# New order of page loads, cache copies, weight roundings and gates, and another bank for the new v rows, in a two-layer trunk

**Trace summary.** The page is one execution under the profiler, slowest core; times in us unless marked ns, Lnnn a source line. Parts: engine busy times, 40 slices in busy tenths (PEclk is TensorE's granted clock), DMA queues, the critical chain, the costliest instruction groups (busy, mean ns, idle before and its releaser), DMA issues.

```text
span 796.1 us, 16921 instructions
## 1 busy us (share of the span) xinstructions
PE 758.9 (95%) x6302; PEld 710.1 (89%) x6302; DVE 558.3 (70%) x996; ACT 408.7 (51%) x815; POOL 123.1 (15%) x210
## 2 busy tenths in 40 slices
PE   8999879999999999999999978799999999999994
PEld 7996878889889999999779977689988999999993
DVE  4474569998679675656764686599886886766675
ACT  5542346676465544344345453576755564444453
POOL 2334431100123200000600143100000000000033
PEclk9999999999999999999999999899999999999997
DMA  8987666633777755655447796545239456655631
GB/s 324 280 285 263 219 188 217 212 107 106 239 268 240 248 180 177 180 183 170 147 140 217 260 297 210 179 134 196 97 103 336 115 179 186 184 176 176 183 130 55
DMA packets 42618, 154.94 MB, mean 195 GB/s; under 512 B 6448, under 2 KB 7472, under 8 KB 41904
## 3 DMA queue, kind: packets, MB, share of 16 engines
q1 hardware_dynamic: 33952, 115.55, 46.0%
q0 software_dynamic: 8592, 38.37, 14.4%
HBM read 145.77 MB, written 13.34 MB: 200 GB/s over the span
## 4 chain that ended last, share of the span: by engine, by line
PE 85%; DVE 7%; issue 3%; DMA 2%; ACT 2%; SPq 1%; ACTq 0%; DVEq 0%
PE bank L712 22%; PE bank L713 22%; PE bank L714 22%; PE bank L730 3%; PE bank L931 3%; DMA ring<-weights_dram 2%; DVE w_lo L1273 2%; PE bank L875 1%; PE bank L723 1%; PE bank L881 1%; PE bank L972 1%; PE bank L886 1%; PE bank L911 1%; ACT w_hi L1074 1%; PE bank L923 1%
## 5 line engine op out<-in xcount | busy, mean ns | idle before, releaser
L1273 DVE TENSOR_TENSOR w_lo<-ring,w_hi 128x1024 fp32r<-128x1024 f32 x202 | 248.0, 1228 | 156.8 <-ACT w_hi L1074 153.0
L712 PE MATMUL bank<-x_hi,w_hi 128*128 128x264 f32 x1208 | 352.6, 292 | 2.3 <-DVE w_lo L1273 2.3
L714 PE MATMUL bank<-x_lo,w_hi 128*128 128x264 f32 x1208 | 344.1, 285 | 0.0
L713 PE MATMUL bank<-x_hi,w_lo 128*128 128x264 f32 x1208 | 344.1, 285 | 0.0
L1074 ACT ACTIVATE w_hi<-ring 128x1024 fp32r<-128x1024 f32 x202 | 213.3, 1057 | 56.9 <-DMA ring<-weights_dram 29.1
L712 PEld LDWEIGHTS bank<-x_hi,w_hi 128*128 128x128 f32 x1208 | 229.5, 190 | 6.6 <-issue 3.3
L713 PEld LDWEIGHTS bank<-x_hi,w_lo 128*128 128x128 f32 x1208 | 229.7, 190 | 0.5
L714 PEld LDWEIGHTS bank<-x_lo,w_hi 128*128 128x128 f32 x1208 | 228.5, 189 | 0.0
L712 PE MATMUL bank<-h_rounded,w_hi 128*128 128x264 f32 x352 | 100.4, 285 | 0.2
L713 PE MATMUL bank<-h_rounded,w_lo 128*128 128x264 f32 x352 | 100.2, 285 | 0.0
L1126 ACT ACTIVATE h<-bank 128x264 f32<-128x264 f32 x88 | 34.6, 393 | 88.6 <-PE bank L714 81.9
(11 more groups left out here) (269 smaller groups left out, 1044.4 us busy)
## 6 DMA issues: line engine op xcount, KB each, us to landing
ring<-weights_dram SPq DMA_DIRECT2D x208, 512.0 KB, 3.8
cache_a<-kcmp_dram POOLq DMA_DIRECT2D x32, 128.0 KB, 3.6
cache_b<-vcmp_dram POOLq DMA_DIRECT2D x32, 128.0 KB, 3.7
cache_a<-ksel_dram POOLq DMA_DIRECT2D x32, 128.0 KB, 4.8
cache_b<-vsel_dram POOLq DMA_DIRECT2D x32, 128.0 KB, 2.8
cache_a<-kwin_dram POOLq DMA_DIRECT2D x2, 2048.0 KB, 11.4
cache_b<-vwin_dram POOLq DMA_DIRECT2D x2, 2048.0 KB, 8.9
kv_dram<-h POOLq DMA_DIRECT2D x2, 1056.0 KB, 6.8
```

Source lines behind the costliest of these rows:

```text
L712: pe.matmul(out, w_high[:, k0 + k, :], high, start=(k == 0), stop=False)
L713: pe.matmul(out, w_rest[:, k0 + k, :], high, start=False, stop=False)
L714: ins = pe.matmul(out, w_high[:, k0 + k, :], rest, start=False, stop=(k == kn - 1))
L1273: dve.tensor_tensor(w_lo[:, slot % RING], ring[:, slot % RING], w_hi[:, d % HI_RING].bitcast(F32), ALU.subtract).then_inc(w_lo_ready, 1)
```

**Timings so far.**

| what | before |
|---|---|
| median of 3 runs | 798.6 us (798.07 to 798.69) |
| the profiled execution: its time, its span | 797.73 us, 796.1 us |
| TensorE matmul busy | 758.9 us (95%) |
| TensorE weight load busy | 710.1 us (89%) |
| VectorE busy | 558.3 us (70%) |
| ScalarE busy | 408.7 us (51%) |
| GpSimd busy | 123.1 us (15%) |
| mean granted TensorE clock | 0.984 of full speed |
| DMA | 154.94 MB, 195 GB/s over the span |

**Computes.**

```python
def compress(k, pe, wc):          # chunks of 16 rows, windows of 32: two halves, own weights each
    ...
    return sum(jnp.einsum('bcsgh,she->bcge', chunks[:, r:r + n_cmp] + pe_r[r], w_r[r])
               for r in range(reps))

def nsa_block(blk, kc, vc, kc_end, ksb, vsb, cover):
    ...
    s_c = jnp.einsum('bqgrh,bcgh->bqgrc', qg, kc) * scale          # compressed keys
    p_c = masked_softmax(s_c, vis_c[None, :, None, None, :])
    o_c = jnp.einsum('bqgrc,bcgh->bqgrh', p_c.astype(vc.dtype), vc)
    ...
    s_s = jnp.einsum('bqgrh,bgqkh->bqgrk', qg, ks) * scale         # selected blocks of 64
    p_s = masked_softmax(s_s, m_s[:, :, :, None, :])
    ...
    s_w = jnp.einsum('bqgrh,bkgh->bqgrk', qg, kw) * scale          # sliding window of 512
    p_w = masked_softmax(s_w, m_w[None, :, None, None, :])
    ...
    o = g[..., 0:1] * o_c + g[..., 1:2] * o_s + g[..., 2:3] * o_w

def trunk_layer(x, pos0, hist, w_in, ...):
    h = jnp.einsum('btd,de->bte', x, w_in)
    (pu, pz, cb, cc, cx, cz, q, kc, vc, ks, vs, kw, vw, ng, az, mg) = jnp.split(h, offs, axis=-1)
    y_a = pool_mixer(pu, pool_hist, pos0, pool_w, pool_scale) * jax.nn.silu(pz)
    hc = cc * cx
    y_b = cb * short_conv(hc, conv_hist, conv_w) * jax.nn.silu(cz)
    gates = jax.nn.sigmoid(ng).reshape(bn, t, N_HEADS, 3)
    y_c, nsa_state = nsa_mixer(...)
    y_c = y_c * jax.nn.silu(az)
    g_a, g_b, g_c = jnp.split(jax.nn.sigmoid(mg), 3, axis=-1)
    merged = (g_a * jnp.einsum('btc,cd->btd', y_a, proj_a)
              + g_b * jnp.einsum('btc,cd->btd', y_b, proj_b)
              + g_c * jnp.einsum('btc,cd->btd', y_c, proj_c))
    y = jnp.einsum('btd,de->bte', merged, w_out)
    out = layer_norm(ALPHA * x + y, ln_g, ln_b)
    ...

def reference(...):               # two layers; the prompt has no history, the sample has pages and states
    ...
```

**Change tried.** Five things change place; nothing is computed otherwise. The loads of the selected pages wait for the first pair's score maxima, and the store of the value tiles and the value pages follow them in GpSimd's program. The two copies of the window caches lose their waits and move from the heads to after the next layer's page loads. The gates step goes from after tile 20 to after tile 17, both counted from 0, ahead of `rope 4`. The weight that was prepared at the tile behind a compress step is prepared at the compress step. The transposed new v rows go through bank OT and no longer through SB. In layer 0 two of the next layer's `pre_k` taps move ahead of the mean.

```diff
--- before.py
+++ after.py
@@ -97,7 +97,7 @@
     {13: [("cmp_k", 0)], 14: [("cmp_v", 0)], 16: [("cmp_sum", 0)], 17: [("cmp_rope", 0)], 18: [("cmp_sum", 1)]})
 AFTER_PLACE = {
     8: [("cmp_swap", 0)], 9: [("rope", 0)], 10: [("cmp_swap", 1)], 11: [("rope", 1)], 13: [("rope", 2)],
-    15: [("rope", 3)], 17: [("rope", 4)], 18: [("k_split", 0)], 19: [("rope", 5)], 20: [("gates", 0)],
+    15: [("rope", 3)], 17: [("gates", 0), ("rope", 4)], 18: [("k_split", 0)], 19: [("rope", 5)], 
     21: [("cmp_scores", 0)], 22: [("cmp_vrows", 0), ("q_split", 0), ("cmp_back", 0)],
     23: [("v_rows", 0), ("v_rows", 1), ("v_new_in", 0)], 24: [("cmp_soft", 0), ("v_new", 0)]}
 
@@ -156,8 +156,8 @@
         order += [("out", i)] + AFTER_OUT.get(i, [])
     if l == DEPTH - 1:
         return order + [("mean", 0), ("square", 6), ("square", 7), ("norm", 0)]
-    order += [("pre_k", 0), ("mean", 0), ("pre_k", 1), ("square", 6), ("square", 7)]
-    order += [("pre_k", t) for t in range(2, KT8)] + [("pre_v", t) for t in range(KT8)]
+    order += [("pre_k", 0), ("pre_k", 1), ("pre_k", 2), ("mean", 0), ("pre_k", 3), ("square", 6), ("square", 7)]
+    order += [("pre_k", t) for t in range(4, KT8)] + [("pre_v", t) for t in range(KT8)]
     return order + [("norm", 0)]
 
 
@@ -217,7 +217,7 @@
         return [(PT1, SB)[i]]
     if step == "one_pv":
         return [OT] if i else []
-    return {"v_new": [SB], "cmp_k": [SA, SB], "gates": [MI],
+    return {"v_new": [OT], "cmp_k": [SA, SB], "gates": [MI],
             "cmp_v": [OT, PT0], "cmp_rope": [MI],
             "cmp_vrows": [SB], "cmp_scores": [SA], "cmp_back": [PT1], "cmp_turn": [PT0], "one_cmp_scores": [SB],
             "one_cmp_turn": [MI], "one_out": [MI]}.get(step, [])
@@ -259,6 +259,10 @@
         for p in range(PAIRS):
             split[l, "scores", p] = split.pop((l, "dense", 25 + 2 * p))
 
+        for n, tile in enumerate(FIRST_TILES):
+            for step, i in COMPRESS_STEPS[l].get(n, []):
+                if step in ("cmp_k", "cmp_v"):
+                    split[l, step, i] = split.pop((l, "dense", FIRST_TILES[n + 1]))
         split[l, "norm", 0] = split[l, "out", KT8 - 1]
         split[l, "out", KT8 - 1], split[l, "out", KT8 - 2] = split[l, "out", KT8 - 2], []
     return split
@@ -577,6 +581,7 @@
                 pool.dma_start(kv_out[bass.ds(l, 1), :, 0:VS].rearrange("a p n t -> (a p) n t"), h[:, 0:VS, :]
                                ).then_inc(k_stored, 16)
 
+                pool.wait_ge(max_ready, l * HEADS + 2)
                 wait_slot(pool, l, "cmp_k", 0)
                 go()
                 load_pages(l, ksel, lambda b, half: k_one[:, bass.ds(b, 1), :, half * P:half * P + P].rearrange(
@@ -610,13 +615,6 @@
                                   ].rearrange("p r b -> p b r"))
                 ins.then_inc(q_pad_ready, 1)
                 pool.wait_ge(q_pad_ready, l + 1)
-                pool.wait_ge(max_ready, l * HEADS + 2)
-                go()
-                pool.dma_start(kwin_out[l], kwin[l]).then_inc(win_copied, 16)
-                pool.wait_ge(max_ready, l * HEADS + 7)
-                go()
-                pool.dma_start(vwin_out[l], vwin[l]).then_inc(win_copied, 16)
-
                 pool.wait_ge(state_ready, 2 * l + 1)
                 go()
                 pool.tensor_copy(state[:, ST_PP:ST_PS].rearrange("p (g t) -> p g t", g=4),
@@ -647,6 +645,9 @@
                     wait_filled(pool, l, "one_pv", 1)
                     go()
                     load_pages(l + 1, vcmp, cmp_dst(cmp_view[1]), cmp_v_landed)
+
+                pool.dma_start(kwin_out[l], kwin[l]).then_inc(win_copied, 16)
+                pool.dma_start(vwin_out[l], vwin[l]).then_inc(win_copied, 16)
 
 
                 for i in range(1, KT8 - 1):
@@ -1341,7 +1342,7 @@
                         dve.wait_ge(v_new_ready, l + 1)
                     elif step == "v_new":
                         wait_filled(dve, l, step, i)
-                        emptied_by(dve.tensor_copy(v_new[:, :], bank[SB][0:2 * NB, 0:2 * P]), step, i)
+                        emptied_by(dve.tensor_copy(v_new[:, :], bank[OT][0:2 * NB, 0:2 * P]), step, i)
                     elif step == "gates":
                         wait_filled(dve, l, step, i)
                         link(dve.tensor_copy(gate[:, 0:96].rearrange("p (q n) -> p q n", q=2),
```

**Predicted.** TensorE, busy 759 of 796 us, was taken as the bound, so only its idle and slow-clock time could be won. The terms 6.6 + 6.5 + 2.5 - 2 = 13.6 us gave 785 us, range 778.5 to 793.

**Effect.** The edit hardly moved the run time (-0.29%).

| what | before | after |
|---|---|---|
| median | 798.38 us (10 runs, 795.5 to 800.02) | 796.11 us (10 runs, 794.76 to 796.92) |
| ratio | | 0.9971, 95% interval 0.9959 to 0.9984 |
| span of the profiled execution | 796.1 us | 794.0 us |
| TensorE matmul busy | 758.9 us | 760.4 us |
| mean granted clock | 0.984 | 0.979 |

The change makes the kernel 0.3% faster, where 1.7% was forecast (796.11 us against 785 us). The waits of TensorE show that the two waits of the earlier trace rows were indeed cut, and that another one, for a rounded weight, stands in their place. Each row gives line, releaser; us in total, times, longest.

The account below looks back on a forecast made before the run.

Parts of the forecast that it names:

- The score wait, 6.6 us: First head's score step: with v_new in OT matmuls start at once, returning about 3.3 us per layer, 6.6 us in all.
- The gates, 6.5 us: Gates step at tile 18, ahead of VectorE's rope and sum work: nearly all of its 6.5 us wait returns.
- The page loads adding little: Layer 1's jammed stretch: page loads leaving it support the gates' 6.5 us rather than adding much.
- The slow clock, 2.5 us: Two 12 us stretches of lowered TensorE clock cost 5.0 us; half, 2.5 us, was counted as returning.
- The copies, 2 us: Window copies in the merge stage: 115 GB/s spare, 4 MB fit in about 36 of 85 us; charged 2 us.
- this way for the time to end badly: Copies take engine time from the weight stream; TensorE stalls some 9 us per layer, clock drops, near 803 us; slower 0.07.

**Why the prediction was wrong.**

The forecast was 785 us, the time 796.11 us. The main cause is the two copies of the window caches (2 MB each), which the change issues back to back beside the merge stage's weight stream. Their packets of 65 KB took the DMA engines from the weights' packets of about 4 KB, a late weight held TensorE up once in each layer (6.8 us in layer 0, 3.1 us in layer 1), and its clock fell with it (0.53 from 276 to 284 us, 0.50 from 624 to 628 us). With the copies alone put back into the heads the kernel took 781.88 us; with the copies left in place but walked in runs of 4 KB it took 782.89 us.

- **The score wait, 6.6 us.** The forecast was that a bank of its own for the new v rows lets the first pair's scores start at once, and that 3.3 us per layer return rather than the whole wait of 10.7 us, since VectorE's order stays. With this bank alone changed the kernel gained 7.4 us (791.90 us, ratio 0.9907; 6.0 to 8.9 us by its interval). Of the 10.7 us of waiting 5.5 us went, and 5.2 us came back at the second pair, where the scores wait for ScalarE's exponentials. The mechanism was right, and the size fits within the noise. How much of the 7.4 us is the clock is not shown: in that trace it rose around the two waits from 0.86 to 1.00 (107 to 119 us) and from 0.72 to 0.99 (498 to 510 us), while elsewhere it fell, as from 1.00 to 0.86 (119 to 131 us).
- **The gates, 6.5 us.** The forecast was that nearly the whole wait for the gates goes when their step comes three tiles earlier. Moved alone they gave 6.5 us (792.27 us, ratio 0.9918), but that the number agrees is in part luck: 3.9 of the 6.5 us of this wait were still in the trace, and two other waits of TensorE (one for the compressed keys, one for rounded weights) fell from 4.2 to 1.6 us. With the whole change the wait is 1.5 us: it goes nearly whole only together with the other parts, and the forecast did count on the page loads and the roundings to support it.
- **The page loads adding little.** With only the loads of the selected pages moved into the heads the kernel took 797.06 us, ratio 0.9984 with an interval that reaches 1.0003. Right.
- **The slow clock, 2.5 us.** The forecast counted half of what two stretches with the clock at 0.86 and 0.72 cost. This was not measured by itself. It is part of the 16.5 us that all but the copies are worth, where 15.6 us had been summed. With the copies back in the heads the mean clock is 0.991, where it was 0.984; counted as the forecast counts, its cost over the span falls from 12.7 to 7.0 us. Stretches in which TensorE waits are in that count too, so how much of the 5.7 us came back as time stays open.
- **The copies, 2 us: the step that failed.** The forecast read 209 GB/s in the merge stage against 324 GB/s at most, called 115 GB/s spare, and let 4 MB fit into it. The cost was 14.2 us (796.11 less 781.88). An average over 85 us does not say who is served first. From 263 to 272 us the copies moved some 3.2 MB and the weights 0.25 MB, about 13 to 1, while their packets were near in number (49 to 69) and 65 KB against 3.6 KB in size. A weight issued behind the copies landed after 16.05 us in layer 0 and 19.08 us in layer 1, where some 9.3 us could be borne and 3.8 us are usual. In layer 0 that made a wait of 6.8 us, and the matmuls then followed at 0.22 us for 5.4 us. The 324 GB/s were no maximum either: they were the highest of a few stretches, the page before the change already has a slice at 336, and with 4 KB runs the engines carried 418 GB/s for 8 us of the merge stage with TensorE fully busy. So there was room for the bytes, as the forecast had it; what was missing was a turn for the weights.

The forecast had named this way for the time to end badly, some 9 us of stall per layer and a lower clock, near 803 us, and gave the slower side a chance of 0.07. By TensorE's progress the loss came out at 9.2 us in layer 0 and 5.8 us in layer 1, stall and slow clock together, and the gains of the other parts covered it.

The Trainium skill, DMA: Bandwidth & Descriptors, section "Queues, rings and completion order", states that each DMA engine takes the queues that have work in turn and drains a whole packet of one before it goes to the next. The traces agree in the main: some 13 to 1 in bytes over 9 us at 49 packets of the copies to 69 of the weights, and 2.10 to 1.06 MB over 9 us with packets of about 4 KB on both sides. That is nearer to even but not even: 538 packets of the copies' queue to 286 of the weights'. A packet on that page holds several descriptors, and no run here shows whether the packets that the profile counts are the same. The same page of the Trainium skill, under "Issuing engines are not separate DMA queues", says that transfers from different engines share the same 16 engines and interleave; the weights, on another queue than the copies, fell to 0.25 MB in 9 us (28 GB/s) all the same, which agrees.

**What to carry to other kernels.**

Before a bulk transfer is moved beside a stream that TensorE lives on, look at the size of its packets (MB over packets, and how many are over 8 KB) and at how long the stream's ring can wait, not at the mean GB/s of the stage. A contiguous DRAM-to-DRAM copy may go in long packets, here of 65 KB; walking it in runs of the stream's packet size, 4 KB, gave this kernel back 13.2 us (796.11 to 782.89 us). And where a change has several parts, a gain that does not appear may be there and be lost further on: the comparison of progress at equal work shows both places.

**What the runs showed of the hardware that was not expected.**

- A 2 MB copy from DRAM to DRAM that is contiguous went in 32 packets of some 65 KB, and the second of the pair took 15.6 us to land in layer 0; with 4 KB runs it took 23.5 us, and the kernel was 13.2 us faster for it.
- Page loads (1.04 MB in 381 packets over 12 us) left the weights 180 GB/s; the copies, in the same kernel and from the same queue, left them 28 GB/s.
- With the copies in runs of 4 KB the core's DMA engines moved 418 GB/s from 276 to 284 us while TensorE never waited, where the busiest of the stretches read before the change had 324 GB/s.
